# A two-layer decoder trunk on one core: GpSimd and ScalarE take one block's gathered expert rows, and the blocks are summed in another order

### What does this kernel compute?

```python
for e in range(N_EXPERTS):
    hid = jax.nn.silu(t @ w_gate[e]) * (t @ w_up[e])
    out = out + gates[:, e:e + 1] * (hid @ w_down[e])
...
x = x + gt2 * grouped_moe(h, ...)
...
def rmsnorm(x, g):
    y = x * lax.rsqrt(jnp.mean(x * x, axis=-1, keepdims=True) + EPS)
    return y * g
```

### Which lines change?

Block 1 is gathered first and block 0 second. Block 0's two gathered choices are no longer added by VectorE: ScalarE multiplies each by its gate in place, and GpSimd adds the two to x, one after the other. The second choice of block 2 goes from TensorE to VectorE. The half blocks are summed and squared in the block order 1, 2, 0, 3, TensorE spreads the last tile's rows in the order of `BACK`, and only block 3's choices are added by products. VectorE takes block 1's reciprocal right after block 2's sums; in layer 0 the other diagonals come in the order 2, 0, 3, and TensorE turns the blocks in the order 1, 2, 0, 3 once six sums are done. In layer 1 GpSimd multiplies block 1 of x with the gain and ScalarE multiplies that by the reciprocal; the other three final rows stay on VectorE, and the stores go 2, 0, 1, 3. At the start the bias load is counted on the semaphore of x and the identity. Declarations of semaphores and their totals are left out below.

```diff
@@ -58,10 +58,12 @@
 MAX_TILES = TILES + OTHERS
 COLUMNS = MAX_TILES + 1
 
-ON_PE = [(2, 1), (TT - 1, 0), (TT - 1, 1)]
-BACK = [(0, 0), (1, 0), (0, 1), (1, 1), (2, 0), (2, 1), (3, 0), (3, 1)]
+ON_PE = [(TT - 1, 0), (TT - 1, 1)]
+ON_POOL, GAINED = 0, 1
+GATHERS, ROWS = [1, 0, 2, 3], [1, 2, 0, 3]
+BACK = [(1, 0), (2, 0), (1, 1), (2, 1), (0, 0), (0, 1), (3, 0), (3, 1)]
 BACK_BANK = [[0, 1, 2, 6], [3, 4, 5, 7]]
-SUMS = [(0, 0), (1, 0), (0, 1), (1, 1), (2, 0), (2, 1), (3, 0), (3, 1)]
+SUMS = [(i, m) for i in ROWS for m in range(2)]
 LIGHT = [r for r, (kind, _, _) in enumerate(STEPS) if kind == "L"]
 
 
...
@@ -525,17 +527,26 @@
                 pool.sem_inc(pool_passed, 1)
                 pool.wait_ge(xt_act[l], turns + TILES)
                 pool.sem_inc(pool_passed, 1)
-                for i in range(TT):
+                for i in GATHERS:
                     for c in range(2):
                         pool.indirect_dma_start(choice[i][c], None, y_rows,
                                                 bass.IndirectOffsetOnAxis(ap=kept_row[:, c * TT + i:c * TT + i + 1], axis=0))\
                             .then_inc(choice_landed[i], 16)
+
+                for c in range(2):
+                    need(pool, choice_scaled, c + 1)
+                    nc.gpsimd.tensor_tensor(x[:, ON_POOL, :], x[:, ON_POOL, :], choice[ON_POOL][c], ALU.add).then_inc(pool_added, 1)
+                    need(pool, pool_added, c + 1)
 
                 pool.wait_ge(xg_landed[l][1], landings(TILES - 1))
                 pool.wait_ge(xg_landed[l][0], turns * 16 + landings(TILES - 2))
                 pool.sem_inc(pool_passed, 1)
                 for landed in choice_landed:
                     need(pool, landed, 32)
+                if l == DEPTH - 1:
+                    pool.wait_ge(consts_landed, (CONSTS + 1) * 16)
+                    need(pool, combined, 2 * ROWS.index(GAINED) + 2)
+                    nc.gpsimd.tensor_tensor(tok[:, GAINED, :], x[:, GAINED, :], final_gain, ALU.mult).then_inc(gained, 1)
                 need(pool, combined, 2 * TT)
 
 
@@ -571,7 +582,7 @@
 
             act.wait_ge(c_landed, 16)
             nc.scalar.activation(cact, cT, ACT.Silu).then_inc(c_ready, 1)
-            act.wait_ge(x_landed, 2 * 16)
+            act.wait_ge(x_landed, 3 * 16)
             act.wait_ge(consts_set, 5)
             for i in range(TT):
                 norm_root(i, first_squares, first_root, i + 1)
@@ -771,9 +782,19 @@
                 nc.scalar.activation(sg[1], banks[3][:, 0:256], ACT.Silu).then_inc(last_silu, 1)
 
                 nc.scalar.activation(table_warm, epsc, ACT.Sqrt)
+                need(act, kept_ready, 2)
+                need(act, choice_landed[ON_POOL], 32)
+                for c in range(2):
+                    nc.scalar.activation(choice[ON_POOL][c], choice[ON_POOL][c], ACT.Copy,
+                                         scale=kept_gate[:, c * TT + ON_POOL:c * TT + ON_POOL + 1]).then_inc(choice_scaled, 1)
                 for n, (i, m) in enumerate(SUMS):
                     need(act, combined, n + 1)
                     (second_half if m else first_half)(i, junk)
+                if l == DEPTH - 1:
+                    act.wait_ge(gained, 1)
+                    act.wait_ge(xhat_ready, l * TT + 1)
+                    nc.scalar.activation(tok[:, GAINED, :], tok[:, GAINED, :], ACT.Copy,
+                                         scale=rstd[:, GAINED:GAINED + 1]).then_inc(gained_row, 1)
 
 
         @block.vector
...
@@ -1243,50 +1264,55 @@
                     nc.vector.tensor_tensor(ysb[1][:, m * 512:(m + 1) * 512], banks[6 + m][:, :],
                                             gtB[:, m * 512:(m + 1) * 512], ALU.mult).then_inc(last_y, 1)
 
-                added = [0]
-
                 def add_choices(i):
 
                     need(dve, choice_landed[i], 32)
                     for c in range(2):
-                        if (i, c) not in ON_PE:
-                            added[0] += 1
-                            nc.vector.scalar_tensor_tensor(out=x[:, i, :], in0=choice[i][c],
-                                                           scalar=kept_gate[:, c * TT + i:c * TT + i + 1],
-                                                           in1=x[:, i, :], op0=ALU.mult, op1=ALU.add).then_inc(choices_added, 1)
-                            need(dve, choices_added, added[0])
+                        if (i, c) not in ON_PE and i != ON_POOL:
+                            link(nc.vector.scalar_tensor_tensor(out=x[:, i, :], in0=choice[i][c],
+                                                                scalar=kept_gate[:, c * TT + i:c * TT + i + 1],
+                                                                in1=x[:, i, :], op0=ALU.mult, op1=ALU.add))
 
                 def add_last(n, i, m):
 
                     need(dve, spread_back, BACK.index((i, m)) + 1)
+                    if i == ON_POOL:
+                        need(dve, pool_added, 2)
                     xs = x[:, i, m * 512:(m + 1) * 512]
                     nc.vector.tensor_tensor(xs, banks[BACK_BANK[m][i]][:, :], xs, ALU.add).then_inc(combined, 1)
 
                 def normed(i):
 
-                    dve.wait_ge(root_ready, l * totals[root_ready] + TT + i + 1)
-                    link(nc.vector.reciprocal(rstd[:, i:i + 1], rstd[:, i:i + 1]))
+                    dve.wait_ge(root_ready, l * totals[root_ready] + TT + ROWS.index(i) + 1)
+                    root_of = nc.vector.reciprocal(rstd[:, i:i + 1], rstd[:, i:i + 1])
+                    if l == DEPTH - 1 and i == GAINED:
+                        root_of.then_inc(xhat_ready, 1)
+                        return
+                    link(root_of)
                     if l < DEPTH - 1:
                         nc.vector.tensor_scalar(norm_diag[:, i * P:(i + 1) * P], ident[:, :], rstd[:, i:i + 1], None, ALU.mult)\
                             .then_inc(xhat_ready, 1)
                     else:
                         dve.wait_ge(consts_landed, (CONSTS + 1) * 16)
                         nc.vector.scalar_tensor_tensor(out=tok[:, i, :], in0=x[:, i, :], scalar=rstd[:, i:i + 1],
-                                                       in1=final_gain, op0=ALU.mult, op1=ALU.mult).then_inc(fin_rows, 1)
-
-                add_choices(0)
-                add_last(0, 0, 0)
+                                                       in1=final_gain, op0=ALU.mult, op1=ALU.mult).then_inc(final_rows, 1)
+
                 add_choices(1)
-                for n in range(1, 4):
-                    add_last(n, *SUMS[n])
+                add_last(0, 1, 0)
+                add_last(1, 1, 1)
                 add_choices(2)
-                for n in range(4, 6):
-                    add_last(n, *SUMS[n])
+                add_last(2, 2, 0)
+                add_last(3, 2, 1)
+                normed(1)
+                add_last(4, 0, 0)
+                add_last(5, 0, 1)
+                if l < DEPTH - 1:
+                    normed(2)
+                add_last(6, 3, 0)
+                add_last(7, 3, 1)
+                if l == DEPTH - 1:
+                    normed(2)
                 normed(0)
-                normed(1)
-                for n in range(6, 8):
-                    add_last(n, *SUMS[n])
-                normed(2)
                 normed(3)
 
                 if l < DEPTH - 1:
@@ -1345,8 +1371,7 @@
                               k == 0, k == KT - 1)
                 last.then_inc(first_used, 1)
                 if k == 2:
-                    pe.wait_ge(x_landed, 2 * 16)
-                    pe.wait_ge(first_bada_landed, 16)
+                    pe.wait_ge(x_landed, 3 * 16)
                     nc.tensor.transpose(banks[7][:, 0:16], bada[0:16, :], ident[0:16, 0:16]).then_inc(first_turned, 1)
                     pe.wait_ge(first_rows, TT)
                     for m in range(RING):
@@ -1365,8 +1390,9 @@
                 else:
                     for k in range(RING):
                         wait_bank(pe, ("h1", k))
-                    for i in range(TT):
-                        pe.wait_ge(xhat_ready, (l - 1) * TT + i + 1)
+                    pe.wait_ge(combined, (l - 1) * totals[combined] + 2 * (TT - 1))
+                    for n, i in enumerate(ROWS):
+                        pe.wait_ge(xhat_ready, (l - 1) * TT + n + 1)
                         for k in range(RING):
                             last = norm_turn(k, i)
                             if i == TT - 1:
@@ -1761,14 +1787,10 @@
                                   choice[i][ON_PE[n][1]][:, m * 512:(m + 1) * 512], False, n == plan_of[i, m][-1])
                     last.then_inc(spread_back, 1)
 
-                for i, m in BACK[0:4]:
+                for i, m in BACK:
                     from_last(i, m)
-                for i in range(2, TT):
-                    for m in range(2):
-                        from_last(i, m)
-                for i in range(2, TT):
-                    for m in range(2):
```

(13 more changed lines are left out.)

6 lines of the change are left out of this document (3 added, 3 removed).

### Where does the old version spend its time?

How to read it: one execution, slowest core, us unless ns; L and a number is a source line. 1 busy time by engine, 2 the same in 40 slices (tenths; PEclk the granted TensorE clock), 3 DMA queues, 4 the chain that set the end, 5 groups by cost and what they waited for, 6 DMA issues and landing times.

```text
span 999.5 us, 13697 instructions
## 1 busy us (share of the span) xinstructions
PE 946.5 (95%) x5131; PEld 559.4 (56%) x5131; DVE 561.6 (56%) x1319; ACT 300.0 (30%) x773; POOL 61.7 (6%) x69
## 2 busy tenths in 40 slices
PE   3799999999899899999999999999999979999996
PEld 1344464667644466675754444666764446667572
DVE  1459897768735552232276689796762355223227
ACT  3121223457511221121142222317761222112113
POOL 0001000200000010010110010030000001001012
PEclk9799999999999899999999999999999999999998
DMA  9987617631184589999687382123006058999936
GB/s 352 360 298 228 224 63 253 244 69 49 43 336 118 221 327 391 421 419 414 180 324 287 149 295 82 54 90 91 23 2 273 22 215 331 394 420 419 416 136 236
DMA packets 88529, 231.59 MB, mean 232 GB/s; under 512 B 37768, under 2 KB 52472, under 8 KB 73984
## 3 DMA queue, kind: packets, MB, share of 16 engines
q1 hardware_dynamic: 79536, 198.21, 53.4%
q0 software_dynamic: 5760, 20.97, 5.8%
q10 hardware_dynamic: 3168, 11.54, 2.8%
HBM read 212.85 MB, written 22.57 MB: 236 GB/s over the span
## 4 chain that ended last, share of the span: by engine, by line
PE 84%; DVE 5%; ACT 4%; DMA 3%; issue 2%; SPq 1%; POOL 1%; DVEq 0%; ACTq 0%; POOLq 0%
PE bank L1301 77%; PE bank L1318 4%; PE bank L1637 2%; DMA wbuf<-in_w_ada 2%; ACT tok L655 2%; DMA shared<-y_rows,ints 1%; DVE tok L948 1%; DVE shared L824 1%; SPq L1828 1%; DVE x L1254 1%; ACT tring L655 1%; ACT pring L566 1%; POOL shared L530 0%; DVE x L1263 0%; ACT qi L666 0%
## 5 line engine op out<-in xcount | busy, mean ns | idle before, releaser
L1301 PE MATMUL bank<-shared,wbuf 128*128 128x512 f32 (+2 forms) x640 | 240.4, 534 | 0.0
L1301 PE MATMUL bank<-wbuf,shared 128*128 128x512 f32 (+3 forms) x672 | 199.2, 494 | 0.0
L1301 PE MATMUL bank<-shared 128*128 128x128 f32 (+8 forms) x1348 | 183.7, 338 | 1.5 <-issue 1.5
L1301 PEld LDWEIGHTS bank<-shared,wbuf 128*128 128x128 f32 (+1 forms) x640 | 110.5, 190 | 124.7 <-issue 117.0
L1301 PEld LDWEIGHTS bank<-shared 128*128 128x128 f32 (+3 forms) x1348 | 138.1, 185 | 46.8 <-issue 42.7
L1301 PEld LDWEIGHTS bank<-wbuf,shared 128*128 128x128 f32 (+1 forms) x672 | 99.5, 178 | 78.7 <-issue 75.1
L1193 DVE TENSOR_TENSOR tring<-bank,tring 128x256 f32<-128x256 f32 x22 | 9.3, 425 | 144.7 <-ACT tring L735 144.7
L566 ACT ACTIVATE shared<-bank 128x512 f32<-128x512 f32 (+3 forms) x60 | 33.7, 561 | 141.0 <-PE bank L1301 140.2
L824 DVE SCALAR_TENSOR_TENSOR shared<-wbuf,small,shared 128x2048 f32<-128x2048 f32 x29 | 69.3, 2390 | 9.4 <-DMA wbuf<-in_w_ada 7.9
L735 ACT ACTIVATE tring<-bank 128x256 f32<-128x256 f32 x22 | 8.5, 384 | 196.7 <-PE bank L1301 196.7
L1301 PE MATMUL bank<-shared,tring 128*128 128x512 f32 x136 | 61.7, 597 | 2.8 <-DVE tring L1239 1.9
(11 more groups left out here) (259 smaller groups left out, 1053.3 us busy)
## 6 DMA issues: line engine op xcount, KB each, us to landing
wbuf<-in_w_ada SPq DMA_DIRECT2D x36, 1024.0 KB, 6.2
shared<-in_w_gate SPq DMA_DIRECT2D x20, 1024.0 KB, 14.5
shared<-in_w_up SPq DMA_DIRECT2D x20, 1024.0 KB, 17.6
shared<-in_w_down SPq DMA_DIRECT2D x20, 1024.0 KB, 17.7
shared<-in_w_ada SPq DMA_DIRECT2D x12, 1024.0 KB, 10.1
wbuf<-in_w_in SPq DMA_DIRECT2D x8, 1536.0 KB, 6.4
wbuf<-in_w_gate SPq DMA_DIRECT2D x12, 1024.0 KB, 11.1
wbuf<-in_w_up SPq DMA_DIRECT2D x12, 1024.0 KB, 13.6
```

Of the source, the lines that this page charges most:

```text
L1301: return nc.tensor.matmul(dst, lhsT, rhs, start=first, stop=last)
```

### How long did it take before?

| what | value |
|---|---|
| median of 3 runs | 999.04 us (996.82 to 1000.32) |
| profiled execution, its own time | 1001.29 us |
| its span | 999.5 us |
| TensorE busy | 946.5 us, 95% |
| VectorE busy | 561.6 us, 56% |
| ScalarE busy | 300.0 us, 30% |
| GpSimd busy | 61.7 us, 6% |
| mean granted TensorE clock | 0.979 of full speed |

### Did it help?

Change in run time: +0.38%.

The changed kernel takes 1001.8 us (median of 22 runs, 999.2 to 1006.5); the kernel before, run beside it, 996.8 us. Two of before's 22 runs took 1760 and 3392 us and are left out of the ratio, which is 1.0038, 95% interval 1.0022 to 1.0053: slower by 0.4%, some 3.8 us (2.2 to 5.3; the two medians as they stand differ by 5.0). The forecast was 1001.7, from a before of 999.04, so +2.7; its size is somewhat low, its sign and its range are right.

What follows compares the result with a forecast made beforehand. TensorE was taken as the bound at layer 0's end, and VectorE's additions with ScalarE's squares at layer 1's. Terms 1.5 + 1.0 + 0.2 = +2.7 us, from a median of 999.04, gave 1001.7 us, range 998.2 to 1003.9.

Steps and rivals of the forecast that it cites:

- The hold: VectorE's additions of block 2: GpSimd's 1024-column addition holds VectorE 1.4 us, bounds 0 and 2.08.
- forecast +1.5: Layer 0's end: clock falls behind TensorE's 2.4 us wait for block 3; turns end at 524.9, not 523.37.
- the 0.9 lies beside it, not on top: Layer 0's end: VectorE's hold alone delays the turns 0.9 us, in parallel with the clock's +1.5, so not added.
- forecast +1.2: Layer 1's end: +1.0 from the late last row and close stores, and +0.2 from the clock.
- The stores' stacking: End of layer 1: two stores issued 0.5 us apart, so the last lands at 1000.05 where now 999.05.
- The clock's +0.2: Layer 1: low clock after TensorE's 1.8 us wait; last sum at 992.1, not 991.3, last root 0.2 later.
- The waits for block 2: VectorE waits for block 2's gathered rows 2.1 us in layer 0 and 1.1 us in layer 1.
- ScalarE's scaling: Block 0's gathered choices: each scaling taken as a square of that shape, 1.06 us.
- The relief comes through: Rival, not slower: GpSimd's turns cost VectorE nothing and the clock holds; 998.0 to 999.0 us, chance 0.2.
- The turns cost but the clock holds: Rival: VectorE's hold costs 0.9 + 1.0 = 1.9 us without a clock fall; 1000.9 us, chance 0.13.
- GpSimd is the bound: Rival, slower still: at 5 us per GpSimd addition, sums wait 2.8 more in both layers; 1004 to 1007, chance 0.12.
- The clock's term: TensorE idling before block 3 drops the clock to 1.2 GHz for 3.4 us: +1.5 in layer 0, +0.2 in layer 1.

Runs made afterwards that it cites:

- the kernel with the filled gap: The changed kernel with two extra TensorE products ahead of block 3's spreads, in its wait for block 3's rows; ratio 1.0037.
- V off: The changed kernel, but block 2's second choice is back on TensorE, with TensorE's order of spreads changed to suit; ratio 0.9993.
- S off: The changed kernel, but block 1's final row is back on VectorE; ratio 1.0051, or 1.0006 with block 2's second choice also back on TensorE.

### Why the prediction came out as it did

**The hold: right mechanism, too small.** The term was 1.4 us, from 0.69 for 512 columns. Measured, VectorE's two additions take 4.78, 5.20 and 2.60 when free: holds of 2.18 and 2.60. What failed is the reading of one pair of rows as a price per column. In the earlier trace rows the product ran until 98.63 (97.10 + 1.53), 0.90 past the end of VectorE's instruction at 97.73: most of its 1.04, so a hold of "part of an instruction" was never shown; I read the 0.69 as a share. An instruction of VectorE's is held for what is left of the GpSimd instruction that runs: 2.18 of 2.36 in layer 0, where that had just begun, and in layer 1 0.63 of the first and 1.97 of the second. A GpSimd addition of 128x1024 takes 2.34 to 2.37 undisturbed (the two of layer 0), above my upper bound of 2.08 (twice the 1.04 of half the width): that bound took for granted that the shape scales. The Trainium skill, SBUF — State Buffer, section Who interferes with whom, calls the shared port pair an exclusive lock, which a VectorE instruction with two SBUF inputs and a GpSimd instruction that reads SBUF contend for. The runs bear it out: single holds of up to 2.18 against 2.36 of work, about half as much in all with half-wide instructions, and none by a memset, which reads nothing.

**Layer 0: +2.11, forecast +1.5.** Every event came: TensorE's wait (2.02; 2.4 forecast), the fall of the clock, 5.39 for four products (forecast 3.4 + 1.7 = 5.1), the wait for ScalarE at block 3's root (1.54). The step that failed is "the 0.9 lies beside it, not on top": I took the clock for the longer of two delays. For layer 0 I had VectorE held only from 509.95 to 510.8, 0.85 and not 1.4, since GpSimd's second addition was to begin 0.7 before VectorE wanted to; in fact its first took 2.34 to 2.37, the second began with VectorE's, and the hold was 2.18. That is 1.33 more, less 0.27 for block 2's earlier landing. So the sixth sum ended 17.79 behind the mark, forecast 16.78, and VectorE's delay is 0.83 (524.2 - 523.37, the forecast's) + 1.01 = 1.8, longer than the clock's 1.5. The turns started 0.26 behind that sum, when TensorE's slow products were through: that much of the 2.11 lies on the clock's side at most, and the kernel with the filled gap, which starts its turns no earlier, gives it nothing. Where two delays end within 0.3 us, a forecast of the longer one is right only by luck.

**Layer 1: +1.74, forecast +1.2.** The stores' stacking came as forecast: +0.87, forecast 1.0 - 0.2 = 0.8. VectorE's last row came 0.87 later, forecast 0.2: the hold is 1.2 larger (2.60 - 1.4), and block 2 was there 0.46 sooner (981.60 - 972.69 = 8.91 behind the mark, forecast 984.1 - 974.73 = 9.37), which makes 0.2 + 1.2 - 0.46 = 0.94. The step that failed here is the same hold. The clock's +0.2 did not come: block 3 was there 11.59 behind the mark, forecast 986.98 - 974.73 = 12.25, so TensorE waited 1.02 and not 1.8, and kept its clock.

**The waits for block 2** were 1.84 and 0.64, forecast 2.1 and 1.1; the landings of blocks 2 and 3 came 0.2 to 0.7 sooner, and the order is neutral, as I had costed it.

**ScalarE's scaling** took 1.13 to 1.15 each, forecast 1.06. GpSimd's product with the gain took 2.86 in place of the 2.37 of the kernel with the order and the split row alone, since it starts at 986.15 under VectorE's second addition (until 986.80), and was ready at 989.0, forecast 990: off the path.

**The rivals.** "The relief comes through" is what happens with V off, as to the hold (0.2 to 1.0, with little behind it), and still brings no gain in time. "The turns cost but the clock holds", 1.9 from the same hold, was nearest to the mechanism: the clock fell, but it did not matter. "GpSimd is the bound" did not come: its pair ended at 506.7 and 985.7, the sums of block 0 that want it start at 510.75 and 988.10.

The median of before was 996.8 in 22 runs and 998.3 to 999.9 in the later sets, so three shown runs leave a forecast in microseconds open by 2 us. That the 1001.7 met 1001.8 is luck: I set out from a before 2.2 us too high and added a change 1.1 us too small (2.3 by the medians). The clock's term rested on luck too. It was taken from one fall behind a wait of 1.78; the same wait is in the profiles of the eleven other kernels, and in none of them did the clock fall behind it.

### What carries over to other kernels?

Work moved from VectorE to GpSimd is relief only where VectorE does not have two-input SBUF instructions in the same microseconds: price the hold as up to a whole GpSimd instruction at its measured width, and ask for each GpSimd instruction which of VectorE's can start behind it. Two edits neither of which shows in the time by itself cost 4 us together here, so a change of several parts is to be priced in each pair. And before a delay is put in the sum, ask what other delay ends beside it: the one found first in the trace (here a visible fall of the clock) may be the one that costs nothing.

### What did the runs show of the hardware?

The clock in this place: TensorE's wait for block 3 in layer 0 was 0.50, 0.82, 1.54, 1.68 and 1.77 us in kernels in which the granted clock stayed at 2.4 GHz, and 2.02, 2.19 and 2.30 in those in which it fell to 1.2 GHz, for 3.4 us each time. The length of the wait alone does not decide, though: the wait of 1.78 in layer 0's attention is in all twelve profiles, and only in the kernel before's did the clock fall behind it (0.89, then 0.50, in the two microseconds from its end; 1.00 in the other eleven).

GpSimd's 128x1024 addition takes 2.36 us (its 128x1024 product 2.37) and its 128x512 product 1.04: 2.3 times as long for twice the width. I had taken the double for an upper bound.

How the loss is divided differs from layer to layer of one kernel: in layer 0 of the changed kernel VectorE lost 2.18 and GpSimd nothing (4.79 for its pair), in layer 1 VectorE 2.60 and GpSimd 0.86 (5.65). With one addition of VectorE's in the pair's time it was 0.5 and 0.87 (5.66), in the layer 0 of the kernel with V off. Each time the engine that was at work went on at its own pace, and the other waited for the rest of its instruction: VectorE's 3.46 beside a GpSimd addition of 2.34 to 2.37 here, GpSimd's 3.29 behind a VectorE addition of 1.28 in the kernel with S off.
